# A two-layer hybrid decoder: another channel order for the gate products, attention in groups of eight heads, and norm squares partly summed on GpSimd

## What was changed

Recurrent channels are laid out in another order: in a group of four tiles (three blocks) each of the first three tiles holds 128 channels of one block, and the fourth holds the 40 channels that remain of each. The gate weights are then full 128x128 tiles and pairs of 64 rows or 64 columns. Attention runs a step over both key/value heads: two scores on partitions 0 to 63 and 64 to 127, and value products for both, now in banks 6 and 7 together, over two steps. The sink enters as the bias of the logarithm on ScalarE, two 128-column activations for one of 256, where it was a product with one row. Of each norm's 8 squares, six are summed by GpSimd with five additions, and 3 products are left of 8. The loads of the down weights are halves in four buffers where they were whole in two; the two halves of a `down` step are kept in their order. The recurrent stage starts with four input products interleaved with four gate-branch products, where it started with seven input products.

```diff
+GROUPS = ((0, 1, 2, 3), (4, 5, 6, 7), (8, 9, 10))
+GATES = ((0, 1), (2,), (3,), (4, 5), (6,), (7,), (8, 9), (10,))
+def gate_tiles(js):
+    tiles = group_of(js[0])
+    small = tiles[-1]
+    if len(js) == 2:
+        return [("full", js[0], js[0]), ("full", js[1], js[1]), ("rows", small, js)]
+    if js[0] != small:
+        return [("full", js[0], js[0]), ("full", small, js[0])]
+    third = [("full", tiles[2], small)] if len(tiles) == 4 else []
+    return [("cols", tiles[:2], small)] + third + [("full", small, small)]
...
+                        elif form == "rows":
+                            for at, j in zip(SMALL_AT, cols):
+                                pe.matmul(ps[banks[j]], wt[at:at + 64, :], xo[at:at + 64, rows + 2, :], start=False, stop=True,
+                        else:
+                            for at, j in zip(SMALL_AT, rows):
+                                pe.matmul(ps[banks[cols]][at:at + 64, :], wt[:, at:at + 64], xo[:, j + 2, :], start=True,
...
             elif kind == "fnorm":
-                for k in range(KD):
-                    pe.wait_ge(fsq_full, nth[("fsq", s, l, t, k)] + 1)
-                    i = pe.matmul(bk, ones_bf, f_sq[:, k, :], start=k == 0, stop=k == KD - 1)
+                pe.wait_ge(fsum_full, (NSUM - 1) * (nth[u] + 1))
+                for m in range(NSUM - 1, KD):
+                    i = pe.matmul(bk, ones_bf, f_place(m), start=m == NSUM - 1, stop=m == KD - 1)
...
             elif kind == "score":
-                pe.matmul(bk, Kf[s][kb // NB % 2][rows, kb % NB * 128:(kb % NB + 1) * 128],
+                for g in range(2):
+                    rows = slice(g * 64, (g + 1) * 64)
+                    pe.matmul(ps[4 + g], Kf[s][kb // NB % 2][rows, kb % NB * 128:(kb % NB + 1) * 128],
             elif kind == "pv":
                 if n == 0:
-                    take(b, job)
+                    for g in range(2):
+                        take(6 + g, ("normo", s, t, q, g))
+                for g in range(2):
+                    pe.wait_ge(mask_full, 2 * p + g + 1)
                     for par in range(2):
-                        i = pe.matmul(bOD[po, 256:512], ones_bf[0:1, 0:64],
-                                      skb[0:1, h0 + par:h0 + 4:2].unsqueeze(2).broadcast_to([1, 2, 128]), start=False,
-                                      stop=True, skip_group_check=True)
+                        pe.matmul(ps[6 + g][po, 0:256], Vsb[s][kb // NB % 2][:, kb % NB, rows], pT3[:, par:4:2, :],
+                                  start=n == 0, stop=False, skip_group_check=True)
+                    for par in range(2):
+                        i = pe.matmul(ps[6 + g][po, 256:512], ones_bf[:, 0:64], pT3[:, par:4:2, :], start=False, stop=last,
...
             elif kind == "normo":
-                act.activation(out=rec, in_=ps[b][:, 256:512], func=AF.Ln).then_inc(rec_ln)
+                    for a in range(2):
+                        at = 4 * g + 2 * hg + a
+                        act.activation(out=rec[:, a * 128:(a + 1) * 128], in_=ps[b][:, 256 + a * 128:384 + a * 128], func=AF.Ln,
+                                       bias=sk[:, at:at + 1]).then_inc(rec_ln)
...
+            elif kind in ("lsq", "fsq"):
+                if 1 <= m < NSUM:
+                    pool.tensor_tensor(out=sums if m < NSUM - 1 else place_of(m), in0=place_of(0) if m == 1 else sums,
+                                       in1=place_of(m), op=ALU.add).then_inc(full)
```

More of the change, by code:

```diff
@@ L37 @@
 NW = 5
+NWD = 4
+NSUM = 6
 TAB_EXP = "natural_log_exp_and_others"
 TAB_GELU = "gelu_apprx_tanh_and_others"
[L42 to L54, removed]
@@ new lines, with channel_order @@
+SMALL_AT = (0, 64)
+def channel_order():
+    at = np.full(LWP, -1)
+    block = 0
+    for tiles in GROUPS:
+        last = tiles[-1] * 128
+        for n, j in enumerate(tiles[:-1]):
+            c = (block + n) * LBLK
+            at[j * 128:(j + 1) * 128] = np.arange(c, c + 128)
+            rest = np.arange(c + 128, c + LBLK)
+            if n < 2:
+                at[last + SMALL_AT[n]:last + SMALL_AT[n] + 40] = rest
+            else:
+                at[last + 40:last + 64] = rest[:24]
+                at[last + 104:last + 120] = rest[24:]
+        block += len(tiles) - 1
+    return at
@@ new lines, with group_of @@
+ORDER = channel_order()
+def group_of(j):
+    return next(tiles for tiles in GROUPS if j in tiles)
+def gate_tiles(js):
[7 more added lines that the diff above has]
+    return [("cols", tiles[:2], small)] + third + [("full", small, small)]
@@ L116, in with_casts @@
                     at = ("down0" if half == 0 else "down", 0, l, 0, m - 1)
-                ahead.setdefault(at, []).append(("wc", "down", ("down", 0, l, 0, m), half))
+                ahead.setdefault(at, []).append(("wc", "down", (("down0", "down")[half], 0, l, 0, m), 0))
     out = []
@@ L461, in build_program @@
     wup_out = [semaphore(f"wup_out{i}") for i in range(3)]
-    wd_out = [semaphore(f"wd_out{i}") for i in range(2)]
+    wd_out = [semaphore(f"wd_out{i}") for i in range(NWD)]
+    half_done = semaphore("half_done")
+    lsum_full = semaphore("lsum_full")
+    fsum_full = semaphore("fsum_full")
     x_in = [[semaphore(f"x_in{b}{i}") for i in range(4)] for b in range(NH_BUF)]
@@ L487, in build_program @@
     wup_in = [semaphore(f"wup_in{i}") for i in range(3)]
-    wd_in = [semaphore(f"wd_in{i}") for i in range(2)]
+    wd_in = [semaphore(f"wd_in{i}") for i in range(NWD)]
     facc_full = semaphore("facc_full")
@@ L527, in build_program @@
                 exp_no[(u[1], u[2], j)] = len(exp_no)
+        elif u[0] == "rblk":
+            for j in u[3]:
+                tuh_no[(u[1], u[2], j)] = len(tuh_no)
         elif u[0] == "lsq":
@@ L538, in squares_of, with f_place, summands, scan_before @@
         return l_sq_after["r" if lk == "r" and s == 1 else "a"]
-    jobs_of = [attn_jobs(t) for t in range(NT)]
-    od_no = {}
-    for u in order:
-        if u[0] == "normo":
-            od_no[u] = len(od_no)
+    def f_place(m):
+        return f_sq[:, m % 3 if m < NSUM else m - 3, :]
+    def summands(squares):
+        return [squares(m) for m in range(NSUM - 1, KD)]
+    groups_of = [attn_groups(t) for t in range(NT)]
+    prob_no = {}
+    for u in order:
+        if u[0] == "prob":
+            prob_no[u] = len(prob_no)
+    scan_list = [u for u in order if u[0] == "rscan"]
+    scan_no = {u: n for n, u in enumerate(scan_list)}
+    def scan_before(s, t, j):
+        older = [n for n in range(scan_no[("rscan", s, t, j)]) if scan_list[n][3] % NG == j % NG]
+        return older[-1] if older else None
+    def blk_of(s, t, j):
+        return ("rblk", s, t, next(js for js in GATES if j in js))
+    prob_list = [u for u in order if u[0] == "prob"]
+    def wait_for_values(eng, p, g):
+        _, s, t, q, n = prob_list[p]
+        if n == len(groups_of[t][q][2]) - 1:
+            b, nn = bank_of[("normo", s, t, q, g)]
+            eng.wait_ge(bank_full[b], nn)
+        else:
+            eng.wait_ge(pt_free, 2 * nth_open[(s, t, q)] + g + 1)
+    nth_open = {}
+    for u in order:
+        if u[0] == "pv" and u[4] < len(groups_of[u[2]][u[3]][2]) - 1:
+            nth_open[u[1:4]] = len(nth_open)
     def before(kind, u):
@@ L577, in lay_out @@
             last_cast[(ring, n)] = cast[n % size]
-    lay_out([t[:2] for t in lw_list], "light", NW, 1)
-    lay_out([(u, 0) for u in order if u[0] == "up"], "up", 3, 1)
-    lay_out([(u, 0) for u in order if u[0] == "down"], "down", 2, 2)
+    lay_out([t[:2] for t in lw_list], "light", NW)
+    lay_out([(u, 0) for u in order if u[0] == "up"], "up", 3)
+    half_list = [u for u in order if u[0] in ("down0", "down")]
+    half_no = {u: n for n, u in enumerate(half_list)}
+    lay_out([(u, 0) for u in half_list], "down", NWD)
     def tile_of(u):
@@ L587, in tile_of, with wait_for_user_before @@
             _, _, name, first, cols = lw_list[n]
-            return ring, n, lw[n % NW][:, 0:cols], lw_out[n % NW], name, first, cols, 0, cols
-        n = nth[v]
+            return ring, n, lw[n % NW][:, 0:cols], lw_out[n % NW], name, first, cols
         _, _, l, _, c = v
         if ring == "up":
[L592 to L606, removed]
+            n = nth[v]
+            return ring, n, wup_s[n % 3].rearrange("p a g b -> p (a g b)"), wup_out[n % 3], f"w_up{l}", c * 128 * 2048, 2048
+        n = half_no[v]
+        half = NPAIR // 2 * 128
+        return (ring, n, wd_s[n % NWD].rearrange("p a b -> p (a b)"), wd_out[n % NWD], f"w_down{l}",
+                (2 * c + (v[0] == "down")) * 128 * half, half)
+    def wait_for_user_before(eng, ring, n):
+        if ring == "light" and n >= NW:
+            old = lw_list[n - NW][0]
+            b, nn = bank_of[old + ("ig", old[3][-1]) if old[0] == "rblk" else old]
+            eng.wait_ge(bank_full[b], nn)
+        elif ring == "up" and n >= 3:
+            b, nn = bank_of[up_order[n - 3] + (1,)]
+            eng.wait_ge(bank_full[b], nn)
```

(99 more changed lines are left out.)

381 lines of the change are left out of this document (184 added, 197 removed).

## What the kernel has to compute

```python
D_MODEL, BATCH, SEQ, LRU_WIDTH, LRU_BLOCKS = 1024, 16, 2048, 1344, 8   # blocks of 168 channels
N_HEADS, N_KV_HEADS, HEAD_DIM, WINDOW, D_FF = 16, 2, 64, 128, 3072

def rms_norm(x, g):
    return x * lax.rsqrt(jnp.mean(x * x, -1, keepdims=True) + EPS) * g

def rg_lru(xr, ...):                       # block-diagonal gates
    r = sigmoid(einsum('bshi,hij->bshj', xb, w_rg) + b_rg)
    i = sigmoid(einsum('bshi,hij->bshj', xb, w_ig) + b_ig)
    log_a = -RG_C * r * softplus(-lam)
    u = sqrt(-expm1(2.0 * log_a)) * i * xr
    h = scan of h[t] = exp(log_a)[t] * h[t-1] + u[t]

def recurrent_block(hn, ...):
    gate = gelu(hn @ w_gate)
    xr = causal_depthwise_conv(hn @ w_in, conv_w, conv_b)
    return (gate * rg_lru(xr, ...)) @ w_out

def banded_sink_attention(q, k, v, sinks): # blocks of 128 queries, own and previous block of keys
    p = exp(masked scores - m)
    denom = sum(p) + exp(sink - m)
    return (p / denom) @ v

def reference(x, ...):
    h = h + recurrent_block(rms_norm(h), ...)
    h = h + conv_ffn(rms_norm(h), ...)     # (gelu(conv(up)_gate) * conv(up)_val) @ w_down
    k, v = shared_kv(h, ...)
    h = h + swa_layer(rms_norm(h), k, v, ...)
    h = h + conv_ffn(rms_norm(h), ...)
```

## Baseline

| what | value |
|---|---|
| time, median of 3 runs | 3569.07 us (3566.58 to 3570.94) |
| the profiled execution | 3572.79 us, span of the slowest core 3571.1 us |
| PE busy | 3236.4 us (91%), granted clock 0.965 |
| DVE, ACT, POOL busy | 2138.5 us (60%), 1911.9 us (54%), 1317.8 us (37%) |
| chain that ended last | PE 62%, DVE 13%, issue 8%, DMA 7%, ACT 5%, POOL 3% |
| POOL product of two 128x512 f32 tiles (L1284) | 1371 ns each, x384 |
| PE waits for its value products (L783) | 24.8 us in all |

### Profiler output for the unedited kernel

How to read it: one execution, slowest core, us unless ns; L and a number is a source line. 1 busy time by engine, 2 the same in 40 slices (tenths; PEclk the granted TensorE clock), 3 DMA queues, 4 the chain that set the end, 5 groups by cost and what they waited for, 6 DMA issues and landing times.

```text
span 3571.1 us, 56338 instructions; the slowest of 8 cores (3543.0 to 3571.1 us)
## 1 busy us (share of the span) xinstructions
PE 3236.4 (91%) x15128; PEld 1397.9 (39%) x15128; DVE 2138.5 (60%) x3013; ACT 1911.9 (54%) x3790; POOL 1317.8 (37%) x1519
## 2 busy tenths in 40 slices
PE   5598889879989999999999999999999999998999
PEld 1133334333434444343444434344344444443444
DVE  4487283652856838375684855638386683837554
ACT  3466165543663836556473654646566383655543
POOL 3748433363350612314162350413335061331322
PEclk9799999989999999999999999999999999999999
DMA  8589743796455433234444433334344443323344
GB/s 240 176 291 305 254 138 121 263 304 208 146 164 169 148 131 115 102 116 148 151 159 153 150 137 113 124 117 157 109 156 160 160 150 128 118 103 117 121 139 153
DMA packets 175969, 572.92 MB, mean 160 GB/s; under 512 B 20530, under 2 KB 28594, under 8 KB 169522
## 3 DMA queue, kind: packets, MB, share of 16 engines
q1 hardware_dynamic: 166450, 535.77, 44.8%
q10 hardware_dynamic: 9216, 33.56, 2.7%
HBM read 498.86 MB, written 70.39 MB: 159 GB/s over the span
## 4 chain that ended last, share of the span: by engine, by line
PE 62%; DVE 13%; issue 8%; DMA 7%; ACT 5%; POOL 3%; SPq 0%; DVEq 0%; ACTq 0%; POOLq 0%
PE psum L707 23%; PE psum L722 16%; PE psum L691 4%; PE psum L672 3%; DVE agv L1115 3%; PE psum L680 3%; DVE acc L1072 3%; PE psum L805 3%; PE psum L733 2%; DVE fxn L1042 2%; PE psum L763 2%; POOL actb L1284 1%; DMA wd<-w_down_b 1%; PE psum L783 1%; PE psum L664 1%
## 5 line engine op out<-in xcount | busy, mean ns | idle before, releaser
L707 PE MATMUL psum<-fxn,wup 128*128 128x512 bf16 x6144 | 1395.9, 383 | 73.4 <-DVE agv L1119 31.3
L707 PEld LDWEIGHTS psum<-fxn,wup 128*128 128x128 bf16 x6144 | 599.9, 99 | 840.1 <-issue 155.7
L948 ACT ACTIVATE agv<-psum,ffnc 128x512 f32<-128x512 f32 x768 | 590.2, 781 | 452.7 <-PE psum L707 380.9
L722 PE MATMUL psum<-actb,wd 128*128 128x512 bf16 x3072 | 725.9, 392 | 43.4 <-POOL actb L1284 23.2
L1115 DVE SCALAR_TENSOR_TENSOR agv<-psum,ffnc,agv 128x511 f32<-128x511 f32 x768 | 571.2, 744 | 200.6 <-ACT tails_f L952 177.4
L1119 DVE SCALAR_TENSOR_TENSOR agv<-psum,ffnc,agv 128x510 f32<-128x510 f32 x768 | 574.7, 748 | 82.1 <-DVE agv L1115 2.8
L1284 POOL TENSOR_TENSOR actb<-agv 128x512 bf16<-128x512 f32 x384 | 521.7, 1371 | 207.1 <-ACT agv L963 137.6
L1270 POOL TENSOR_TENSOR agv<-agv,hal 128x4 f32<-128x4 f32 x288 | 67.5, 234 | 1380.9 <-DVE agv L1115 1361.9
L1034 DVE TENSOR_TENSOR h<-psum,h 128x512 f32<-128x512 f32 x256 | 176.7, 691 | 503.0 <-PE psum L722 324.4
L722 PEld LDWEIGHTS psum<-actb,wd 128*128 128x128 bf16 x3072 | 296.8, 100 | 459.7 <-issue 150.1
L1179 DVE TENSOR_TENSOR attT<-psum,rec 128x256 bf16<-128x256 f32 x128 | 54.3, 424 | 387.1 <-ACT rec L1014 387.1
(11 more groups left out here) (101 smaller groups left out, 3402.0 us busy)
## 6 DMA issues: line engine op xcount, KB each, us to landing
wup<-w_up_b SPq DMA_DIRECT2D x336, 512.0 KB, 3.6
wd<-w_down_b SPq DMA_DIRECT2D x112, 768.0 KB, 4.7
stage<-w_up SPq DMA_DIRECT2D x48, 1024.0 KB, 10.5
w_up_b<-wup SPq DMA_DIRECT2D x48, 512.0 KB, 11.1
stage<-w_down SPq DMA_DIRECT2D x32, 768.0 KB, 8.2
lw<-w_in_b SPq DMA_DIRECT2D x77, 256.0 KB, 3.1
lw<-w_gate_b SPq DMA_DIRECT2D x77, 256.0 KB, 3.9
lw<-w_out_b SPq DMA_DIRECT2D x56, 352.0 KB, 6.3
```

What stands on the lines that cost most here:

```text
L707: i = pe.matmul(bk, w[:, k, g, :], f_xn[:, k, :], start=k == 0, stop=k == KD - 1)
L722: i = pe.matmul(ps[b], wd_s[n % 2][:, k, :], actb[:, k, :], start=k == 0, stop=k == NPAIR - 1)
L948: act.activation(out=acc[:, g, :], in_=ps[b], func=AF.Identity, bias=ffnc[:, l, ch, 3:4], scale=ffnc[:, l, ch, 2:3]).then_inc(facc_full)
```

## A guess before measuring

PE was taken to bound the kernel where the change acts, busy 91% of the span. Savings of 95 us sure and 75 needing side-by-side products, 170 less 75 coming back, gave 3474 us, 8 in 10 between 3410 and 3530.

## On the chip

The kernel now needs 2.3% more time.

The changed kernel took 3646.95 us in the median of 8 runs (3643.06 to 3660.59), the kernel before 3567.83 us beside it (8 runs). The ratio is 1.0231, with a 95% interval of 1.0214 to 1.0248. The forecast had been 3474 us.

A forecast was written before the change was run, and what follows sets the result against it.

The forecast's parts named there:

- the forecast gain of 95 us: Whole kernel: 170 us saved on PE less 75 us that come back, net about 95 us, for 3474 us.
- Its time should fall with the products removed, as far as no new wait takes their place: PE, taken as the bound where the change acts: removed products shorten its time unless new waits appear.
- the mixed start of the recurrent stage saves a few: Start of the recurrent stage, input products interleaved with gate-branch products: a saving of a few us.
- Removed outright: 128, some 30 us; if the pairs run side by side another 96 slots, about 20 us: Gate products, 560 cut to 432: some 30 us sure, about 20 us more if the paired products overlap.
- the first term: Gate products of the recurrent stages: 128 removed outright, some 30 us saved.
- 5 of 8 products go in 32 norms, 160 at 0.24 us: Norm square sums on PE: 160 products removed, 37 us saved.
- 28 us for the sink, 25 for strict pairs, 30 for scores on different rows: PE's attention products over 124 steps: savings from the sink product, value products in strict pairs, and paired scores.
- A wait of about 0.9 us at some 56 groups, 50 us: Attention: the next group's value products wait for normalisation to free banks 6 and 7, 50 us lost.
- Delayed masks and sums cost PE perhaps 25 us: GpSimd's 160 additions, about 200 us of its work, delay masks and sums: perhaps 25 us lost on PE.
- the strongest way to slower: Pairs don't overlap; GpSimd's additions delay masks and gated products over 1 us in most steps: about 3590 us; slower 0.04.

## Review

### Why the prediction was wrong

The main cause of the kernel being slower is 84 extra loads of ScalarE's function table, 12 in each of seven recurrent stages (197 in place of 113). The new plan moved the recurrence's exponentials by one or two steps, and the steps at which `schedule` holds back the feed-forward GELUs stayed. With those steps moved along, the changed kernel gained back 56 to 60 of its 79 us. With the GELUs held back two steps too late in the kernel before, and nothing else changed, it also made 197 loads and became 75 us slower. The trace shows the way: table loads of 1.28 us stand in ScalarE's queue ahead of the evictions of the up products, and TensorE's wait for those banks rose from 31.3 to 86.5 us.

A second cause, of like size, is why the forecast gain of 95 us is missing as well. Pairs of gate tiles hold four PSUM banks at once, and taking them apart, with the recurrent stage's plan of before in place, made the kernel 72 us faster. A third cost, the value products' wait for two banks, was in the forecast at 50 us and is worth 54 to 61.

Point by point:

- "Its time should fall with the products removed, as far as no new wait takes their place": TensorE's busy time did fall, by 94 us, but only attention was looked through for new waits. The step that failed is that the sum took the recurrent stage as a subtraction of products, with the remark that "the mixed start of the recurrent stage saves a few". The order that the new plan gives to ScalarE was not read, though it stands in the changed kernel: exponentials at steps 4 to 6 against GELUs held back at 6 and 7. In place of a small saving it cost 56 to 75 us.
- "Removed outright: 128, some 30 us; if the pairs run side by side another 96 slots, about 20 us" for the gates: in the changed kernel nothing of it was left: the gate products sat idle 82.7 us, where it was 23.0 before. A pair of gate tiles takes the whole ring of four PSUM banks at once, and TensorE waited for ScalarE's GELU of the bank just filled. With the recurrent stage's step plan of before put back the kernel took 3597.05 us (1.0069 of before); with the pairs then taken apart into single full tiles too, at the same 432 products, it took 3524.7 us (0.9866), 72 us less. In that form the recurrent stages were 30 us shorter than before. That this is the first term's size may be chance, since the norm sums and the halved loads lie in the same stages.
- "5 of 8 products go in 32 norms, 160 at 0.24 us": the 37 us of it were not there. With the 8 products back and GpSimd's additions left out, the changed kernel was 5 to 9 us faster, and the one with the recurrent stage's plan of before some 13 us. In part the products had stood in waiting time: when they came back, TensorE's wait for the squares of a light norm fell from 30.2 to 23.2 us and the projections' wait for VectorE from 27.8 to 19.8. The granted clock of cores 0 to 3 rose too in the changed kernel, from 0.953 to 0.957 up to 0.960 to 0.961; 0.005 of 3630 us is some 18 us of full-speed time, an estimate from these numbers. What raised the clock was not isolated, so the share of each stays open.
- 28 us for the sink, 25 for strict pairs, 30 for scores on different rows: the mechanism right, the size too high. A step's attention part fell from 1.40 to 0.88 us, which is 64 us over 124 steps for 83 forecast. The term mis-sized is the value and denominator products, which took 0.56 us a step where 0.43 was estimated, so 10 us in place of 25; the two scores took 0.32 us for 0.53, 26 us for 30.
- "A wait of about 0.9 us at some 56 groups, 50 us" for banks 6 and 7: right. The changed kernel's trace has 53.5 us at 50 waits. With value products in four banks in place of two, the changed kernel with the GELU batches moved back was 54 us faster, and the one with the recurrent stage's plan of before 61 us.
- "Delayed masks and sums cost PE perhaps 25 us", and as the strongest way to slower, over 1 us in most steps: GpSimd's additions didn't make the loss. Its busy time rose by 169 us (1317.8 to 1486.7) for some 200 forecast, and the value products' wait for the masks only from 16.5 to 17.3 us. Without the additions the changed kernel still took 1.0206 of before. The pairs, which this way to slower had as not overlapping, did overlap in the scores.

On table loads, the Trainium skill, ScalarE: Activation LUTs, section "Table sets: the hidden batching unit", has the rule to batch activations by set and not by function. The runs agree, at 56 to 60 and 75 us for breaking it. The page's 2.7 us for a switch is not what these traces have: a load takes 1.283 us, and in the changed kernel's trace a load that started at 2035.97 us was followed by the next activation at 2037.26. On the pairs, the Trainium skill, TensorEngine Tiling (Array Packing), under "Gotcha 1: PSUM Pressure", says that row tiling needs different banks for different row tiles. The kernel is written so: each half of a pair has a bank of its own, four for the two gates, and with the plan of before in place 46.9 us of waits came with it. No run tried two halves in one bank.

Put together from the runs: from 1.0069 with the plan of before, tile-by-tile gates take 0.0203 and the value products' extra banks 0.0165. If both added up the kernel would stand at 0.970, about 3461 us, an estimate. That combination was not run. That it lies near the forecast of 3474 us is no support for the forecast, which had neither of the two recurrent costs.

### What to carry to other kernels

When a step plan is moved, look for every other list of step numbers that was tuned against it, and count ScalarE's table switches before and after; the count can be read from the program without a chip. A product saved is worth its slot only if the PSUM banks of its neighbours come free as early as before: a form that needs the whole ring at once can cost more than it saves. On an engine that waits for others in the same stretch, what a removed product gives back is found by putting it back alone: here 160 removed products gave back nothing.

### What the runs showed of the hardware that was not expected

Waits cost more than their length. In the later six of the changed kernel's seven recurrent stages the granted clock was 0.947 to 0.964 of full speed on core 6, where before it was 0.977 to 1.00 on the same core, and the whole-kernel mean was 0.953 to 0.958 against 0.965 to 0.973 over the cores. The timeline of PE in the changed kernel with the GELU batches moved back, behind a wait for the last input tile of a group:

```profile
1971.25 1.01 PE L768 MATMUL psum<-xo,lw 128*128 128x512 bf16 x2 [6.83 <-DVE xo L1182]
...
1974.25 4.58 PE L804 MATMUL psum<-fxn,wup 128*128 128x512 bf16 x15
...
1979.53 3.62 PE L804 MATMUL psum<-fxn,wup 128*128 128x512 bf16 x16
```

Stretches of the same core behind that wait: from:to and length in us, busy us and instructions of PE, PEld, DVE, ACT and POOL, then the granted clock and the DMA share:

```profile
1973.00:1975.00 2.00, 2.00 (x6) 0.39 (x5) 0.00 (x0) 1.76 (x4) 0.00 (x0) 0.50 0.00 0
...
1977.00:1979.00 2.00, 1.95 (x10) 0.92 (x10) 0.75 (x1) 0.91 (x3) 0.00 (x0) 1.00 0.00 0
```

After the wait of 6.83 us the up products of a step took 4.58 us (one record of the sixteen is missing), and those of the next step 3.62 us. In the kernel with the recurrent plan of before, sixteen of them behind a wait of 3.10 us took 4.88 us, with a granted clock of 0.50 from 2035 to 2037 us. So such a wait cost 1.0 to 1.3 us more in the up products that followed, for part of which the clock stood at the lower of its two levels (1.2 and 2.4 GHz). With the pairs taken apart those waits went, the later six recurrent stages had 0.977 to 0.992 (core 2), and the cores' clocks over the whole kernel were 0.963 to 0.967. The Trainium skill, TensorE: Matmul & The Clock Gate, has in its Part 1 that TensorE's clock is gated and has to warm up. The traces agree: the granted clock was 0.50 behind the wait of 6.83 us and 1.00 again from 1977 us on.
